# An encoder block on 8 cores: VectorE's scan in one group of 20 units with products over a bank's end, own buffers for the gates, one last sum in the feed-forward part

## What was changed

It does five things. (1) VectorE's scan runs in one group of 20 units: an instruction of the local part and of the correction has 640 elements where it had 512 and 128. Their two products no longer fit one bank each; `sx1` begins in bank 5 and ends in bank 6, `sx2` begins in bank 6 and ends in bank 7. (2) The mask's place in bank 5 is taken by `sx1`, so VectorE's `cd_weights` read `maskb` in SBUF. (3) Each of the 16 gated pieces has its own `usc` buffer; only pieces 2 and 3, which share the first two places with 0 and 1, still wait for a DMA. (4) `advance` issues 4 scan instructions ahead of a gate, where it issued 6, and 2 behind a strip set, where it issued 6. (5) The order of the 32 feed-forward steps is a table `FF`; its last two steps are (6, 3) and (7, 3), and their products are summed in PSUM, so that 8 of 256 additions by VectorE go. The semaphore `st1` goes with the second group.

```diff
-    pb = [root.enter_context(nc.psum_tensor("p_pb%d" % i, [128, 512], F32)) for i in range(8)]
+    pall = root.enter_context(nc.psum_tensor("p_pb", [128, 4096], F32))
+    pb = [pall[:, 512 * i:512 * i + 512] for i in range(8)]
...
-    usc = [sb("usc%d" % i, [128, 512], BF16, SG + 2048 + 1024 * i) for i in range(2)]
+    usc = [sb("usc%d" % i, [128, 512], BF16, SG + 2048 + 1024 * (i % 2) if i < 4 else ZS + 16384 + 1024 * (i - 4)) for i in range(16)]
...
+    FF = [(fc, b) for fc in range(6) for b in range(4)] + [(fc, b) for fc in (6, 7) for b in range(3)] + [(6, 3), (7, 3)]
+    LASTOF = {fc: max(i for i, x in enumerate(FF) if x[0] == fc) for fc in range(8)}
+    OUTS = [(step, ti, half) for step in range(32) if step != 30 for ti in range(4) for half in range(2)]
...
-    mask_ps = pb[5][:, 256:272]
+    sx1, sx2 = pall[:, 2816:3456], pall[:, 3456:4096]
...
+        def ffn_out_last():
+
+            T.wait_ge(*at("hid", (30, 3)))
+            for n in range(240, 244):
+                out_bank(n)
+                out_part(n, 30, True, False)
+            T.wait_ge(*at("hid", (31, 3)))
+            for n in range(240, 248):
+                if n >= 244:
+                    out_bank(n)
+                    out_part(n, 30, True, False)
+                out_part(n, 31, False, True)
...
-            if n >= 2:
+            if n in (2, 3):
                 V.wait_ge(*at("cw_out%d" % (n % 2), n - 2))
-            V.tensor_tensor(usc[n % 2][:], pb[vb][:], sgts[v % 2][:], op=ALU.mult).then_inc(*sig("vgx", v))
+            V.tensor_tensor(usc[n][:], pb[vb][:], sgts[v % 2][:], op=ALU.mult).then_inc(*sig("vgx", v))
...
-                tt(cdb[q % 3][:, dg], cwx[:, 4 * q + dg, :].unsqueeze(2).to_broadcast([128, 40, 16]), mask_ps.unsqueeze(1).to_broadcast([128, 40, 16]),
+                tt(cdb[q % 3][:, dg], cwx[:, 4 * q + dg, :].unsqueeze(2).to_broadcast([128, 40, 16]), maskb[:].unsqueeze(1).to_broadcast([128, 40, 16]),
                    ALU.mult).then_inc(*sig("cd_v", (q, dg)))
...
-            yield from scan_local(V, "scan", 0, 16, pb[6], pb[7], tab)
-            yield from scan_local(V, "scan", 16, 20, pb[6], pb[7], tab)
-            yield from mixed(scan_carry(V, "scan", 0, 20, pb[6], pb[7], tab), 38, all_cd(), 12)
+            yield from scan_local(V, "scan", 0, 20, sx1, sx2, tab)
+            yield from mixed(scan_carry(V, "scan", 0, 20, sx1, sx2, tab), 38, all_cd(), 12)
...
-            advance(sc, 6)
+            advance(sc, 4)
             gated(v)
...
-            advance(sc, 6)
+            advance(sc, 2)
...
-            yield from scan_corr(V, "scan", "st0", 0, 16, pb[6], pb[7], tab)
-            yield from scan_corr(V, "scan", "st1", 16, 20, pb[6], pb[7], tab)
+            yield from scan_corr(V, "scan", "st0", 0, 20, sx1, sx2, tab)
 
         co = corr()
-        advance(co, 16)
+        advance(co, 8)
         advance(cd_weights(3), 5)
         advance(co, 1000)
```

More of the change, by code:

```diff
@@ L500, in hidden @@
         def hidden(step, f):
-            fc, b = step // 4, step % 4
+            fc, b = FF[step]
             if b == 0 and f == 0:
@@ L517, in hidden, with out_bank, out_part @@
             mm.then_inc(*sig("h_mm", (step, f)))
+        def out_bank(n):
+            if n >= 4:
+                T.wait_ge(*at("acc", n - 4))
+        def out_part(n, step, first, last):
+            fc = FF[step][0]
+            ti, half = OUTS[n][1:]
+            for f in range(4):
+                mm = T.matmul(pb[4 + n % 4][:, :], hid[step % 2][:, f, ti * 128:(ti + 1) * 128], w2c[fc % 2][:, f, half * 512:(half + 1) * 512],
+                              start=first and f == 0, stop=last and f == 3)
+            if last:
+                mm.then_inc(*sig("o_mm", n))
         def ffn_out(step):
-            fc, b = step // 4, step % 4
+            fc, b = FF[step]
             if b == 0:
@@ L525, in ffn_out @@
                 for half in range(2):
-                    n = 8 * step + 2 * ti + half
+                    n = ON[step, ti, half]
                     if n == 0:
                         T.wait_ge(*at("zf", 15))
[L529 to L534, removed]
+                    out_bank(n)
+                    out_part(n, step, True, True)
+        def ffn_out_last():
[6 more added lines that the diff above has]
+                if n >= 244:
+                    out_bank(n)
+                    out_part(n, 30, True, False)
+                out_part(n, 31, False, True)
         WB_AT = {7: (0,), 8: (1, 2), 9: (3,), 11: (4,), 12: (5, 6), 17: (7,), 19: (8, 9), 20: (10,), 21: (11,), 23: (12, 13), 24: (14,)}
@@ L577, in tensor_program @@
             transposes2(t)
[L578 to L581, removed]
+        for step in range(30):
+            for f in range(4):
+                hidden(step + 1, f)
             ffn_out(step)
+        for f in range(4):
+            hidden(31, f)
+        ffn_out_last()
     def scalar_program(A):
@@ L763, in scalar_program @@
                     relu(step + 1, f)
-            if step < 28:
+            fc, b = FF[step]
+            if fc < 7:
                 continue
             for ti in range(4):
-                t = 4 * (step - 28) + ti
+                t = 4 * b + ti
                 s4 = ss[t % 4]
@@ L776, in scalar_program @@
                     for half in range(2):
-                        A.wait_ge(*at("acc", 8 * step + 2 * ti + half))
+                        A.wait_ge(*at("acc", ON[step, ti, half]))
                         A.activation(sq2[:, half * 512:(half + 1) * 512], h[:, t, half * 512:(half + 1) * 512], AF.Square, accum_out=s4[:, 3 * half:3 * half + 1]).then_inc(*sig("h_sq", ("f", t, half)))
@@ L1175, in final_norm @@
                 V.scalar_tensor_tensor(h[:, t, cs], h[:, t, cs], s4[:, 2:3], gfin[:, cs], op0=ALU.mult, op1=ALU.mult).then_inc(*sig("fin", (t, half)))
-        for n in range(256):
-            step, ti, half = n // 8, n % 8 // 2, n % 2
-            t = 4 * (step % 4) + ti
+        before = {}
+        for n, (step, ti, half) in enumerate(OUTS):
+            fc, b = FF[step]
+            t = 4 * b + ti
             V.wait_ge(*at("o_mm", n))
-            if step >= 4:
-                V.wait_ge(*at("acc", n - 32))
-            elif n < 32:
+            if (t, half) in before:
+                V.wait_ge(*at("acc", before[t, half]))
+            else:
                 V.wait_ge(*at("h_rstd", 15))
+            before[t, half] = n
             sl = h[:, t, half * 512:(half + 1) * 512]
             tt(sl, sl, pb[4 + n % 4][:, :], ALU.add).then_inc(*sig("acc", n))
-            if step >= 28 and half == 1:
+            if fc == 7 and half == 1:
                 if t == 15:
@@ L1406, in squared @@
             if f == 0 and step >= 2:
-                G.wait_ge(*at("o_mm", 8 * (step - 2) + 7))
+                G.wait_ge(*at("o_mm", ON[step - 2, 3, 1]))
             tt(hid[step % 2][:, f, :], rl[f % 2][:], rl[f % 2][:], ALU.mult).then_inc(*sig("hid", (step, f)))
@@ L1412, in gpsimd_program @@
         for step in range(32):
-            if step % 4 == 0 and step // 4 + 1 < 8:
-                load_w(step // 4 + 1)
+            if FF[step][1] == 0 and FF[step][0] + 1 < 8:
+                load_w(FF[step][0] + 1)
             if step + 1 < 32:
```

18 lines of the change are left out of this document (6 added, 12 removed).

## The program it belongs to

```python
h = concat([meta, x], axis=1)                       # (4, 4112, 1024)
z = rms_norm(h, norm_mix_g)
p = z @ w_in                                        # value | gate | S5 input, 512 each
conv_out = conv_module(value, gate, ...)            # u = value*sigmoid(gate); depthwise conv,
                                                    # width 31; LayerNorm over 512 channels; silu
ssm_out = s5_mixer(ssm_u, ...)                      # 32 groups, 64 complex states each, two directions:
                                                    # s[t] = lam_bar * s[t-1] + b_bar @ u[t]; then gelu, GLU
h = h + concat([conv_out, ssm_out]) @ w_out
h = h + square(relu(rms_norm(h, norm_ffn_g) @ w_ff1)) @ w_ff2      # 1024 -> 4096 -> 1024
out = rms_norm(h, norm_final_g)[:, 16:]
```

## Where the time went without the edit

| | |
|---|---|
| median of 3 runs | 911.02 us (909.88 to 911.04) |
| the profiled execution | 910.17 us, span of its slowest core (core 7) 908.9 us |
| spans of the 8 cores | 901.6 to 908.9 us |
| TensorE / VectorE / ScalarE / GpSimd busy in the span | 85% / 54% / 39% / 44% |
| granted TensorE clock, mean of core 7 | 0.955 of full speed |

### Its profile

One profiled execution on the slowest core, in us unless ns is written; L12 is line 12 of the kernel. 1 busy time (PEld: TensorE's weight loads), 2 busy tenths in 40 slices (PEclk: granted clock), 3 DMA queues, 4 the chain that ended last, 5 costly groups with the idle time before them and its releaser, 6 DMA issues.

```text
span 908.9 us, 14623 instructions; the slowest of 8 cores (901.6 to 908.9 us)
## 1 busy us (share of the span) xinstructions
PE 775.3 (85%) x4584; PEld 385.8 (42%) x4584; DVE 493.2 (54%) x938; ACT 358.4 (39%) x590; POOL 396.4 (44%) x431
## 2 busy tenths in 40 slices
PE   1457658589878994699999999999999999999993
PEld 0233335245334573245544444444444444444441
DVE  5746875837799763446634344343343343342568
ACT  5878976533124546546631211211211112112453
POOL 3777994846899524000052423324333233323230
PEclk9988898899988997899999999999999999999997
DMA  8469985453458785697050500505013050320035
GB/s 254 131 192 239 179 165 128 101 88 45 63 82 91 73 161 157 181 268 208 1 93 1 85 9 9 85 1 93 0 25 69 1 93 1 52 42 1 35 128 209
DMA packets 64779, 87.20 MB, mean 96 GB/s; under 512 B 7584, under 2 KB 47648, under 8 KB 64704
## 3 DMA queue, kind: packets, MB, share of 16 engines
q1 hardware_dynamic: 49584, 66.18, 30.9%
q0 software_dynamic: 14400, 19.76, 13.8%
q10 hardware_dynamic: 720, 0.33, 0.1%
HBM read 86.56 MB, written 19.45 MB: 117 GB/s over the span
## 4 chain that ended last, share of the span: by engine, by line
PE 64%; issue 8%; DVE 8%; ACT 7%; POOL 5%; DMA 4%; SPq 3%; DVEq 0%; ACTq 0%; POOLq 0%
PE p_pb L515 24%; PE p_pb L532 23%; PE p_pb L488 5%; PE p_pb L365 3%; SPq L1483 3%; ACT s_zt L591 2%; POOL s_yv L1398 2%; PE p_pb L287 2%; PE p_pb L406 1%; ACT s_zt L596 1%; PE p_pb L416 1%; PE p_pb L417 1%; DMA scr_uc<-s_usc 1%; POOL s_cw L1280 1%; DMA s_h<-xl 1%
## 5 line engine op out<-in xcount | busy, mean ns | idle before, releaser
L787 DVE TENSOR_TENSOR s_h<-s_h,p_pb 128x512 f32<-128x512 f32 x288 | 194.7, 685 | 260.0 <-PE p_pb L532 248.1
L1280 POOL TENSOR_TENSOR s_hid<-s_rl 128x512 bf16<-128x512 f32 x128 | 132.6, 1039 | 322.0 <-ACT s_rl L756 322.0
L532 PE MATMUL p_pb<-s_w2c,s_hid 128*128 128x512 bf16 x1024 | 226.7, 379 | 3.0 <-DVE s_h L787 3.0
L515 PE MATMUL p_pb<-s_zf,s_w1c 128*128 128x512 bf16 x1024 | 226.4, 379 | 0.0
L756 ACT ACTIVATE s_rl<-p_pb 128x512 f32<-128x512 f32 x128 | 76.0, 596 | 327.4 <-PE p_pb L515 318.0
L532 PEld LDWEIGHTS p_pb<-s_w2c,s_hid 128*128 128x128 bf16 x1024 | 99.8, 98 | 124.8 <-issue 5.1
L515 PEld LDWEIGHTS p_pb<-s_zf,s_w1c 128*128 128x128 bf16 x1024 | 100.2, 98 | 120.0
L287 PE MATMUL p_pb<-s_zsl,s_winu 128*128 128x512 bf16 x256 | 69.3, 422 | 10.0 <-ACT s_ust L612 9.5
L264 PE MATMUL p_pb<-s_ident,s_zt 128*128 128x128 bf16 (+1 forms) x264 | 25.3, 253 | 45.0 <-ACT s_zt L596 36.2
L365 PE MATMUL p_pb<-s_zsl,s_winv 128*128 128x512 bf16 x256 | 58.0, 386 | 6.3 <-DVE s_usc L997 5.0
L596 ACT ACTIVATE s_zt<-s_xt,s_ss 128x1024 bf16<-128x1024 f32 (+1 forms) x33 | 38.0, 1153 | 18.9 <-POOL s_ss L1280 18.9
(11 more groups left out here) (195 smaller groups left out, 956.9 us busy)
## 6 DMA issues: line engine op xcount, KB each, us to landing
s_xt<-xl SPq DMA_DIRECT2D x32, 512.0 KB, 5.8
s_h<-xl SPq DMA_DIRECT2D x16, 512.0 KB, 16.8
s_w1c<-w_ff POOLq DMA_DIRECT2D x8, 1024.0 KB, 11.8
s_w2c<-w_ff POOLq DMA_DIRECT2D x8, 1024.0 KB, 11.2
out<-s_h SPq DMA_DIRECT2D x15, 512.0 KB, 2.6
s_wstv<-w_in SPq DMA_DIRECT2D x4, 1024.0 KB, 8.6
s_kf<-scr_rs SPq DMA_DIRECT2D x8, 384.0 KB, 16.6
s_wstu<-w_in SPq DMA_DIRECT2D x4, 512.0 KB, 12.4
```

The lines of the kernel that those rows point to most:

```text
L515: mm = T.matmul(pb[(2 + f) % 4][:, :], w1c[fc % 2][:, k, f * 128:(f + 1) * 128], zf[:, k, b * 512:(b + 1) * 512], start=(k == 0), stop=(k ...
L532: mm = T.matmul(pb[4 + n % 4][:, :], hid[step % 2][:, f, ti * 128:(ti + 1) * 128], w2c[fc % 2][:, f, half * 512:(half + 1) * 512], start=( ...
L787: return V.tensor_tensor(o, a, b, op=op)
L1280: return G.tensor_tensor(o, a, b, op=op)
```

## Timing with the edit

The edit hardly moved the run time (-0.29%).

| | before | after |
|---|---|---|
| median | 910.8 us (909.04 to 912.64, 20 runs) | 907.98 us (905.75 to 910.72, 20 runs) |
| ratio, 95% interval | | 0.9971 (0.9963 to 0.998) |
| profiled execution, span of the slowest core | 910.17, 908.9 | 905.75, 904.6 |
| mean span of the eight cores, profiled execution | 905.2 | 901.9 |

The kernel became faster by 0.29%, 2.6 us (1.8 to 3.4). The forecast was 4.4 us. The profiled execution of the changed kernel is the fastest of its 20, so its span (904.6, where my sum gave 904.5) flatters the prediction; the median does not.

What follows compares the result with a forecast made beforehand. Bound: a chain of waits from the convolution through state output and loads to TensorE's back-to-back feed-forward matmuls, then a VectorE-bound tail. Front +2.3 and tail -6.7 gave -4.4 us: median 906.6, range 898.0 to 910.5.

Steps and rivals of the forecast that it cites:

- front: Everything up to the convolution's end, which shifts the feed-forward part: 2.3 us slower.
- tail: Last feed-forward results, bound by VectorE: TensorE's last 64 matmuls without a hole, VectorE's last addition 6.7 us earlier.
- One group: VectorE's scan: 640 elements take about 826 ns, a bank's end costs nothing, seven steps give back 4.6 us.
- Gate buffers: Gates: VectorE's 4.86 us DMA wait and TensorE's two holes go, so gate matmuls end 2.65 us earlier.
- Strips and pair 0: Before the convolution: 6 us off the strips; pair 0 then waits for uc's read, starting at 269 for 275.30.
- The mask: VectorE's 16 weight instructions: each waits about 0.4 us for GpSimd and delays it 0.57, 9.1 us in all.
- Rivals B: Convolution weights: the mask costs little, GpSimd's delay under about 4 us; time 901.3 down to 898.1; chance 0.20.
- C: Convolution weights: GpSimd loses VectorE's whole instruction each time, 13.0 us in all; time 910.0 to 911.7; chance 0.12.
- D: Convolution weights: each VectorE weight costs GpSimd more than itself; at 1.1 us each, time 914.6; chance 0.06.
- Pairs 6 and 8: Convolution: pair 6 waits for VectorE's weights, pair 8 for GpSimd's, starting at 299.6, 1.8 us later than 297.79.
- the clock: Convolution: TensorE's matmuls at the 1.2 GHz level behind new holes ahead of pairs 6 and 8, 0.5 us.
- rival E: Tail: squares of step 31 come 3 us late, TensorE waits in its last set; tail -3.7, time 909.6; chance 0.05.

Runs made afterwards that it cites:

- e_front: The changed kernel with the old feed-forward order and without the one last sum in PSUM, against the changed kernel's source; 913.45 us, ratio 1.0049 to the kernel before.
- e_tail: The kernel before with only the feed-forward order table `FF` and the one last sum added; 903.54 us against 909.75, ratio 0.9936.
- e_ps_two: e_mask_ps with two scan groups (16 and 4 units) and six scan instructions per gate and strip set again; 903.00 us, ratio 0.9917.
- e_ps_usc2: e_mask_ps with two gate buffers again in place of sixteen; 899.76 us, ratio 0.9879.
- e_mask_ps: The changed kernel with VectorE's mask back in PSUM, the table of powers packed to 20 units; 897.99 us, ratio 0.9878.

## Afterwards

### Why the prediction was right, and where its size was off

**Direction and mechanism: right.** A front that loses, a tail that gains more; e_front and e_tail show each alone. The front's size was off, and part of what looks right in it is luck, as said under pairs 6 and 8.

**One group: right.** 821 to 829 ns per instruction, no price for the bank's end that shows. Its worth lies in the strips and the earlier pair 0, as said there: with the counts of instructions 3.5 us, once the mask is out of the way (e_ps_two).

**Gate buffers: right on the holes, wrong on their worth.** TensorE's gates have no hole, and the last matmul of the gates ends at 258.5 in the mean over the cores, where it was 261.3: 2.8 us earlier, for 2.65. But that comes at least as much from the smaller count per gate. With the count alone (e_ps_usc2, two buffers and four instructions) the gates end at 259.2, with the buffers alone (e_ps_two, 16 buffers and six instructions) at 259.9, and with both (e_mask_ps) at 258.6. Without the buffers e_ps_usc2 loses 0.6 us at the sums' end and nothing that its ratio shows.

**Strips and pair 0: right.** 269 forecast, 268.26 on core 0, 268.8 in the mean, after a wait for the read of uc (5.80 us on core 0).

**The mask: right in kind, a little high.** VectorE waits 1200 - 811 = 389 ns per weight (0.4 forecast). GpSimd lost 82.6 - 74.4 = 8.2 us or 0.51 per instruction, for 9.1 and 0.57; its weights begin at 292.4 in the mean and at 293.6 at the latest, for 294.5. Rivals B (under 4 us), C (13.0) and D (over 13.9) are refuted by that number. Nor did a 16-bit mask make VectorE's instruction short, as B allowed: 0.81 us at 266.55. The Trainium skill, page "SBUF — State Buffer", section "Who interferes with whom", has whoever comes second block fully for the whole instruction. The rows at 268.52 and 269.28 agree that one waits for the other, but GpSimd never lost the whole 0.81 us on core 0: it lost 0.39 to 0.65 per meeting, and 0.58 even at 266.64, where VectorE had come first by 0.09 us. The rows do not show what sets the size.

**Pairs 6 and 8: the step that was mis-sized.** Pair 8 was to start at 299.6 and to be 1.8 us later than before; with 0.5 us for the clock the front was +2.3. Pair 8 did start earlier than that, at 296.93 on core 0, and 298.67 on the latest core. But I took 297.79 for its place before, from the slowest core, where pair 0 was the latest of all. On the other cores GpSimd's lateness had less to hide behind. In the changed kernel pair 8 starts 5.1 us after GpSimd's first weights, in the mean. Before, it started 12.4 us after them on core 7 (285.42 and 297.79), so there GpSimd could lose 7.3 us for nothing; on core 6 it started 9.2 us after them, and could lose 4.1. Core 6, before and after:

```profile
292.94 1.26 PE L406 MATMUL p_pb<-s_uc,s_cd 128*128 128x256 bf16 x10
```
```profile
288.80 2.29 PE L411 MATMUL p_pb<-s_uc,s_cd 128*128 128x256 bf16 x10 [2.63 <-DVE s_cd L816]
...
298.67 2.29 PE L411 MATMUL p_pb<-s_uc,s_cd 128*128 128x256 bf16 x10 [2.64 <-POOL s_cd L1306]
300.76 1.65 PE L421 MATMUL p_pb<-s_yv,s_blk 128*128 128x512 f32 x2
```

Pair 8 moved by 5.7 us there, and by -0.7 on core 7 (297.79 to 297.06). In the mean over the cores pair 8 is 2.2 us later (295.2 to 297.4). That this is near the forecast 1.8 is luck: both places were taken 2 to 3 us too late, and the errors nearly cancel. The sums' end is 3.2 us later: matmuls at the low clock behind pair 8's holes made the other 1.0 us. For this term I had taken 0.5, a size that no run shows. The front costs 3.2 us by the profile of the changed kernel, 4.3 by that of e_front, and 4.5 (3.4 to 5.6) by e_front's ratio, not 2.3.

**The tail: right.** -6.7 forecast, 23.1 - 29.7 = -6.6 in the profile, -6.6 in the mean span of e_tail, -5.8 (-4.6 to -7.0) by its ratio. The squares of step 31 kept nobody waiting (rival E).

**The sum.** 4.5 - 5.8 = -1.3 from the two halves, -2.6 measured for both together, the same within the intervals, which are 0.8 to 1.2 us either way. The forecast of -4.4 lacked 1.8 us. The front has at least half of that (0.9 us by the profile, 2.2 by e_front); whether the tail gave less than its rows say, 5.8 for 6.7, the intervals leave open.

### What to carry to other kernels

A change of several parts hides losses: half of this one cost 4.5 us, and undoing one operand's place (16 columns of PSUM) turned a gain of 0.29% into one of 1.22%. Before an operand of a repeated VectorE instruction moves from PSUM to SBUF, look at what GpSimd does at that time and who waits for GpSimd next. And read a loss that must first use up slack on every core, not on the slowest one: slack differs by core, and the slowest core may be the one that has most of it, as it had here (7.3 us against 4.1).

### What the runs showed of the hardware

- A VectorE operand or result that reaches over the end of a PSUM bank had no cost that shows: 821 to 829 ns for 640 elements, where the line through 293 ns for 128 and 693 for 512 gives an estimate of 826.
- 16 VectorE instructions of 640 elements with both inputs in SBUF, beside a GpSimd that is always busy, cost GpSimd 8.2 us and VectorE itself 6.3 (19.0 against 12.7 us). Cut into 32, they cost GpSimd's scan 5.5 us, its first four weights another 1.0, and VectorE 14.3, of which I estimate some 2 us as the price of more instructions (32 times 0.475 us against 16 times 0.811): smaller pieces make the sum worse, and move it to VectorE. With one input in PSUM neither engine lost anything that shows (811 ns, a GpSimd scan of 74.4 us).
- In the rows above a TensorE hole of 2.6 to 3.2 us was followed by matmuls at the 1.2 GHz level (2.29 us for ten matmuls that take 1.26), for some 5 us on core 0, and one of 1.29 or 1.41 us was not. Over all cores of the ten kernels the holes inside the convolution, behind pair 0, sort the same way: the 21 of 0.92 to 1.90 us had no slow matmul behind them, and the 39 of 2.40 us or more all had (1.94 to 2.29 us for the ten).
